# Sums of squares of the attended values: one product in full single precision, or two one-pass products of a high and a low half

## The diff under test

The squares are written a second time by ScalarE, rounded to F32R (`sq_hi`); VectorE subtracts this from the full square (`sq_lo`, in the place of `S1`); each half of the sum becomes two products of F32R operands into the same bank. The second square waits until level 4, whose room it takes, has been read.

```diff
+        sq_hi = at("sq_hi", [P, T], 19424 + 3 * TT, F32R)
+        sq_lo = at("sq_lo", [P, T], 5472, F32R)
+        ones_r = sb("ones_r", [P, P], F32R)
...
+        sqh_ready = sem("sqh_ready")
...
                     for half in range(2):
                         u = SA_USE + half
                         bank = bank_free(h, u)
-                        mm(bank, keep["ones"][:, :], S1[:, 512 * half:512 * half + 512], start=True, stop=True).then_inc(rec_ready[u % 2], 1)
+                        cols = slice(512 * half, 512 * half + 512)
+                        mm(bank, ones_r[:, :], sq_hi[:, cols], start=True, stop=False)
+                        mm(bank, ones_r[:, :], sq_lo[:, cols], start=False, stop=True).then_inc(rec_ready[u % 2], 1)
...
                 def attention_square(h):
 
                     act.wait_ge(tb_free, tb_use(h, "p7"))
-                    a(S1[:, 0:T], OA, ACT.Square).then_inc(sqa_ready, 1)
+                    a(S1[:, 0:T], OA, ACT.Square)
+                    act.wait_ge(rec_ready[L_USE[4] % 2], rec_use(h, L_USE[4]))
+                    a(sq_hi[:, :], OA, ACT.Square).then_inc(sqh_ready, 1)
...
+                def square_low(h):
+                    dve.wait_ge(sqh_ready, h + 1)
+                    v.tensor_tensor(sq_lo[:, :], S1[:, 0:T], sq_hi[:, :].bitcast(F32), ALU.subtract).then_inc(sqa_ready, 1)
...
                     level(h, 6)
                     level(h, 7)
+                    square_low(h)
                     sample_updates(h)
...
                     level(h, 7)
+                    square_low(h)
                     sample_attended(0)
                     sample_updates(h)
                     sample_attended(1)
...
-                v.memset(keep["ones"][:, :], 1.0)
+                link(v.memset(keep["ones"][:, :], 1.0))
+                v.tensor_copy(ones_r[:, :], keep["ones"][:, :])
```

## What the kernel has to compute

```python
def rms_norm(x, g):
    xf = x.astype(jnp.float32)
    y = xf * lax.rsqrt(jnp.mean(xf * xf, axis=-1, keepdims=True) + EPS)
    return (y * g.astype(jnp.float32)).astype(x.dtype)

def mixer_out(o_attn, o_rec, subln, lam_init, w_out):
    ...
    oa = (rms_norm(o_attn, subln) * (1.0 - lam_init)).reshape(B, T, ATTN_WIDTH)
    return jnp.concatenate([oa, o_rec.astype(oa.dtype)], axis=-1) @ w_out
```

## The kernel as it stood

| what | profiled execution |
|---|---|
| its own time | 1590.61 us |
| its span | 1588.8 us |
| granted TensorE clock, mean | 0.974 |
| busy share PE / DVE / ACT / POOL | 95% / 59% / 31% / 32% |
| the 8 products with `ones` (16 records of 128x512) | 592 / 1061 / 1222 ns (min / median / max of a record) |
| the four records of the last head, at 694.86 us | 1.98 us |
| VectorE's weighting of level 7, 128x512, first head | 0.68 us |
| logarithms of the two halves on ScalarE, first head | 1.26 us, behind a table load of 1.28 us |

### Profiler output for the unedited kernel

How to read it: one execution, slowest core, us unless ns; L and a number is a source line. 1 busy time by engine, 2 the same in 40 slices (tenths; PEclk the granted TensorE clock), 3 DMA queues, 4 the chain that set the end, 5 groups by cost and what they waited for, 6 DMA issues and landing times.

```text
span 1588.8 us, 24366 instructions
## 1 busy us (share of the span) xinstructions
PE 1503.0 (95%) x9601; PEld 1423.3 (90%) x9601; DVE 939.2 (59%) x1501; ACT 493.6 (31%) x972; POOL 501.8 (32%) x235
## 2 busy tenths in 40 slices
PE   7998999799989998879999999999999999999998
PEld 5886889698979896759999999999999999999998
DVE  6557435743574456745567475665747566574744
ACT  6636445644564455254441010111101011110111
POOL 0011411141114021213308254361725526172520
PEclk9999989998999999989999999999999999999999
DMA  8221003100310031726012020101202010120102
GB/s 277 69 62 41 27 16 95 40 28 16 95 40 28 16 94 53 225 89 186 15 41 81 15 80 27 53 27 53 67 21 72 27 53 27 53 67 27 54 0 110
DMA packets 124591, 97.90 MB, mean 62 GB/s; under 512 B 4615, under 2 KB 114572, under 8 KB 124524
## 3 DMA queue, kind: packets, MB, share of 16 engines
q1 hardware_dynamic: 122366, 92.39, 18.8%
q10 hardware_dynamic: 2158, 4.59, 0.8%
HBM read 77.45 MB, written 19.52 MB: 61 GB/s over the span
## 4 chain that ended last, share of the span: by engine, by line
PE 54%; ACT 1%; issue 0%; POOL 0%; ACTq 0%; DVE 0%
PE f_dn L2135 5%; PE f_gp L143 5%; PE f_dn L2136 5%; PE f_up L143 5%; PE f_dn L2137 5%; PE f_gp L145 5%; PE f_gp L144 5%; PE f_up L144 5%; PE f_up L145 5%; PE f_up L2037 2%; PE f_up L2038 2%; PE f_up L2039 2%; ACT f_hi L2215 0%; PE f_gp L2166 0%; PE f_dn L2104 0%
## 5 line engine op out<-in xcount | busy, mean ns | idle before, releaser
L135 POOL TENSOR_TENSOR m_hi<-m_raw,ones 128x1024 fp32r<-128x1024 f32 x66 | 163.2, 2473 | 447.4 <-PE f_gp L145 279.1
L2443 DVE TENSOR_TENSOR room<-room,f_dn 128x352 f32<-128x352 f32 x264 | 137.7, 522 | 118.7 <-PE f_dn L2137 118.7
L143 PE MATMUL z_ps<-h_hi,w_hi 128*128 128x352 f32 x600 | 205.4, 342 | 2.5 <-POOL w_lo L572 2.5
L145 PE MATMUL z_ps<-h_hi,w_lo 128*128 128x352 f32 x600 | 197.0, 328 | 0.0
L144 PE MATMUL z_ps<-h_lo,w_hi 128*128 128x352 f32 x600 | 196.7, 328 | 0.0
L136 POOL TENSOR_TENSOR m_lo<-m_raw,m_hi 128x1024 fp32r<-128x1024 f32 x66 | 186.1, 2819 | 5.2
L2135 PE MATMUL f_dn<-f_ahi,m_hi 128*128 128x352 f32 x528 | 172.1, 326 | 3.8 <-issue 3.8
L143 PE MATMUL f_gp<-f_hi,m_hi 128*128 128x352 f32 x528 | 172.6, 327 | 0.5 <-DVE room L2330 0.5
L2136 PE MATMUL f_dn<-f_alo,m_hi 128*128 128x352 f32 x528 | 170.9, 324 | 0.0
L2137 PE MATMUL f_dn<-f_ahi,m_lo 128*128 128x352 f32 x528 | 170.7, 323 | 0.0
L143 PE MATMUL f_up<-f_hi,m_hi 128*128 128x352 f32 x528 | 170.5, 323 | 0.0
(11 more groups left out here) (324 smaller groups left out, 3194.3 us busy)
## 6 DMA issues: line engine op xcount, KB each, us to landing
w_raw<-w_in SPq DMA_DIRECT2D x28, 512.0 KB, 3.9
m_raw<-w_gate SPq DMA_DIRECT2D x22, 512.0 KB, 3.8
m_raw<-w_up SPq DMA_DIRECT2D x22, 512.0 KB, 3.9
m_raw<-w_down SPq DMA_DIRECT2D x22, 512.0 KB, 5.1
room<-x_d SPq DMA_DIRECT2D x3, 1408.0 KB, 7.0
room<-x_prompt SPq DMA_DIRECT2D x8, 512.0 KB, 7.3
s_kp<-cache_k SPq DMA_DIRECT2D x16, 256.0 KB, 2.9
m_raw<-w_out SPq DMA_DIRECT2D x8, 512.0 KB, 5.2
```

The lines of the kernel that those rows point to most:

```text
L135: link(nc.gpsimd.tensor_tensor(hi, raw, ones.rearrange("p (o c) -> p o c", o=1).broadcast_to(list(raw.shape)), ALU.mult))
L143: nc.tensor.matmul(out, whi[:, k, :], hi[:, k, :], start=(k == 0), stop=False)
L145: last = nc.tensor.matmul(out, wlo[:, k, :], hi[:, k, :], start=False, stop=(k == chunks - 1))
L2443: v.tensor_tensor(acc[:, d, piece(n)], acc[:, d, piece(n)], dn[b][:, 0:PW], ALU.add).then_inc(dn_free[b], 1)
```

## Forecast, written ahead of the run

A serial chain across the engines, not TensorE, was taken to bound the end of the first three heads. Plus 1.8 us there and some 0.5 us gained in the last head gave plus 1.3 us: 1592.5 us, range 1585 to 1597.

## Timing with the edit

About level: a run takes 0.48% more time than it did.

The kernel became slower: 1596.28 us median of 8 runs (1592.38 to 1599.43) against 1589.85 us of 8 runs of before (1581.57 to 1592.82). The ratio is 1.0048, with a 95% interval of 1.0026 to 1.0071, which is 7.6 us of 1590 (4 to 11); the medians lie 6.4 us apart. The profiled execution of after took 1594.0 us.

A forecast was written before the change was run, and what follows sets the result against it.

The forecast's parts named there:

- a sum of plus 1.3 us: Whole kernel: plus 1.8 us over the first three heads, less some 0.5 us in the last; under a tenth of a per cent.
- the second square delays level 7: First three heads: the second square queues ahead of ScalarE's exponential, so level 7 starts about 0.96 us later.
- the subtraction delays the updates by another 0.8 us: First three heads: VectorE's subtraction, estimated 1.2 us, precedes the sample updates; 0.43 us was idle, so 0.8 us delays them.
- 1.75 had been forecast: First three heads: the products of the sums start about 1.75 us late, behind the second square and the subtraction.
- the two products of a head shrink: Sums of the first three heads: from 1.89 us each to 0.93 us a pair; first pair ends 0.96 us sooner after its start.
- the logarithm to 0.75 us late: First three heads: the logarithm, whose table load waited for the first product, comes about 0.75 us late.
- TensorE's next long work, which needs that bank, 0.3 to 0.8 us: End of each of the first three heads: TensorE's next long work, needing the sums' bank, comes 0.3 to 0.8 us late.
- Three heads: plus 1.8 us: The first three heads together: the change was to cost 1.8 us.
- the last head gains 0.5 us: Last head: second square behind the exponential, VectorE waiting anyway; products fall from 1.98 to about 1.0 us, logarithm some 0.5 us earlier.
- The way to the other side: TensorE's queue sets the next head's start: 2 us a head gained, clock rises sooner, about 1584 us; faster by over 0.5%: 0.06.

## Afterwards

### Why the prediction was wrong

The forecast was no measurable change, by a sum of plus 1.3 us; measured was plus 0.48% (0.26% to 0.71%), 7.6 us. Its level of 1592.5 us stood on three runs of before, whose median was 1592.48 us; eight runs gave 1589.85 us. That the measured 1596.28 us lies inside the stated range of 1585 to 1597 us is owed to this high level and to the width of the range, and not to the sum.

The main cause of the measured outcome: at the end of each of the first three heads, the shortened sums (the products with ones) and the later work leave TensorE at half clock for 10.2 us, where it had been 6.8, 6.8 and 3.4 us, and products that the change does not touch pay for it: the sample updates ahead of the sums (3.78 us in place of 2.62 in the first head) and the output products behind them (4.97 us in place of 4.21). From a head's first square to the next head's first transposes ("head end") it took 17.6 us in place of 15.65, 15.64 and 14.64, 6.9 us together. With the one-pass products alone, without the second square and the subtraction, the kernel was already 0.34% slower than before (0.15% to 0.53%); and when the number of these products was doubled, the half clock ended after 6.8 us and each head end took 15.64 us in place of 16.73.

The times of the whole kernel go with the clock as well. Measured side by side, 22 runs of before averaged 1586.3 us at a mean granted clock of 0.9739, and 12 runs with the one-pass products alone 1591.1 us at 0.9703. Among the 22 runs alone, a straight line gives 1.15 us for each thousandth of clock; by this estimate the clock accounts for some 4.1 of the 4.8 us between the two.

- That the second square delays level 7, the last of the recurrence, by 0.96 us was right: 0.94 us in the first head. With both squares and without the subtraction the head ends were 17.62 to 17.67 us, 0.9 us above the products alone.
- That the subtraction delays the updates by another 0.8 us holds only while TensorE keeps its clock. VectorE did take 1.21 us for it, as estimated, but then waited 0.24 us for TensorE's sample updates at half clock, which would have been the last to come without it too; leaving it out made the head ends no shorter. The sums started 2.23 us late where 1.75 had been forecast. With TensorE's idle time ahead of level 7 filled, TensorE's part of the updates ran at full clock, VectorE's part of them stood behind the subtraction, TensorE idled 1.07 us for it, and the sums started 1.52 us late.
- That the two products of a head shrink was right: from their start to the output products it took 3.43 us in place of 4.44. The forecast let this bring the logarithm to 0.75 us late and the next long work to 0.3 to 0.8; it was 1.38 and 1.22 us (232.92 and 235.20 us, after a square at 223.76, against 232.38 and 234.50, after a square at 221.84).
- The step that failed is the one that ended the sum there, "TensorE's next long work, which needs that bank, 0.3 to 0.8 us. Three heads: plus 1.8 us". It took TensorE's clock as given. With the idle time filled, which kept the clock full through the sample updates, the output products of the first head began 0.48 us late, inside the forecast; in the change as it is, 1.22 us. And they themselves became longer: 4.21 us at a mean clock of 0.86 before, 4.97 us at 0.72 after, and 6.37 us at 0.55 with the products alone. So of the 1.98 us that the first head end lost, an estimated 1.5 us are the clock's, and 0.5 us the delay that had been forecast. In the third head, where the half clock had been short before, the loss was 2.96 us.
- That the last head gains 0.5 us is not shown. It took 24.1 us in place of 25.3, from its square to the next stage, but with the tile of ones added and the products of before it took 24.5 us in another trace, and with the products alone 26.4: the clock that the stretch meets differs by more than the forecast gain.
- The way to the other side that the prediction named, the clock rising sooner with shorter products, is the reverse of what the runs showed.

By its parts, added up over the three head ends: the products alone 4.3 us, the second square 2.8 us more, the subtraction nothing more. They do not simply add: with the full-precision products kept, the square and the subtraction alone made head ends of 16.75, 18.13 and 18.15 us, 7.1 us more than before. What stays open: there is one trace to a kernel, and the third head end of the same products took 14.64 us in the trace of before and 13.92 us in that with the tile added; and four of these kernels measured 3 to 5 us more than their head ends account for, inside or near their intervals. The change with the idle time filled is the plainest case: its head ends (16.91 to 17.20 us) are 5.4 us above before together, and its ratio of 1.0079 (1.0051 to 1.0108) stands for 8 to 17 us.

### What to carry to other kernels

Where TensorE is at half clock and has long work next, time taken out of its products is not simply won: read the granted clock of the stretch that follows, and ask what the clock did after the work that is to be shortened. Before work is moved into another engine's queue, look at what stands behind it in that queue, and for whom it is the last wait. Differences of half a per cent want many runs, and a yardstick inside the trace that is shorter than the spread between two traces.

### What was not expected of the hardware

More work made a stretch shorter: with two one-pass products of 512 columns to each half of the sum, TensorE was at half clock for 10.2 us of the head end, and with four, 0.43 us apart, for 6.8 us, in all three heads. In the first head of both traces the clock fell at 228.5 us, while TensorE was at work on the sample updates, some 2.4 us after it had idled 1.6 us ahead of level 7; it rose at 238.7 us with two products and at 235.3 us with four. The Trainium skill, "TensorE: Matmul & The Clock Gate", section "What's actually happening", says that "the default state is throttled, and activity releases the throttle"; the trace of the doubled products agrees in this, with its 6.8 us against 10.2.

The same program met the half clock at other times from head to head: 6.8, 6.8 and 3.4 us in the trace of before, and 6.8, 6.8 and none in that of the same products with only a tile added. The runs of one kernel spread with it: of 62 runs of before, the fastest took 1578.17 us at a mean granted clock of 0.983, the slowest 1596.67 us at 0.969.

At half clock the two sums in full single precision of the first head took 3.71 us, from the start of the first to the start of what follows on TensorE (230.76 to 234.47 us); the eight one-pass products of the doubled kernel, 0.43 us apart, took 3.72 us (229.85 to 233.57). The Trainium skill, "FP8 and Floating Point Precision", section "TensorE Precision Notes", gives true FP32 four passes; the traces agree, with four one-pass products in the time of one.
